# Turnings of the residual moved into the first tile of the next product, memory units moved ahead of them

**Profile.** How to read it: one execution, slowest core, us unless ns; L and a number is a source line. 1 busy time by engine, 2 the same in 40 slices (tenths; PEclk the granted TensorE clock), 3 DMA queues, 4 the chain that set the end, 5 groups by cost and what they waited for, 6 DMA issues and landing times. The chain is left out here.

```text
span 3358.3 us, 44573 instructions
## 1 busy us (share of the span) xinstructions
PE 2867.9 (85%) x17480; PEld 2252.9 (67%) x17480; DVE 2453.2 (73%) x4657; ACT 769.2 (23%) x1989; POOL 628.9 (19%) x520
## 2 busy tenths in 40 slices
PE   8999977777776988777777778998798999997898
PEld 8889843333332888433333327998687999997898
DVE  7455667777787976777777778877646878867786
ACT  4223212222221433122222222011323001023300
POOL 0000044444454000444444440000000000000000
PEclk9999998888888999888888989999889999999999
DMA  6454599999999534999999995655014666652464
GB/s 213 146 171 153 177 418 420 417 410 419 401 404 421 171 129 156 411 419 417 410 419 399 399 420 186 199 174 165 17 34 147 190 199 184 201 179 94 121 189 144
DMA packets 470273, 868.23 MB, mean 259 GB/s; under 512 B 18864, under 2 KB 398640, under 8 KB 402352
## 3 DMA queue, kind: packets, MB, share of 16 engines
q0 software_dynamic: 73728, 536.90, 38.7%
q1 hardware_dynamic: 396048, 328.24, 30.9%
q10 hardware_dynamic: 288, 0.24, 0.0%
HBM read 855.89 MB, written 9.44 MB: 258 GB/s over the span
## 5 line engine op out<-in xcount | busy, mean ns | idle before, releaser
L2746 PE MATMUL banks<-arena,arena 128*128 128x512 f32 x1744 | 919.3, 686 | 323.0 <-ACT arena L2821 323.0
L2746 PEld LDWEIGHTS banks<-arena,arena 128*128 128x128 f32 x1744 | 373.0, 221 | 850.9 <-issue 456.2
L2704 POOL DMA_INDIRECT arena<-in_peer_uv,arena x512 | 623.9, 1219 | 1321.8 <-PE banks L2746 663.8
L2979 DVE CUSTOM_DVE_ANT_0 arena<-arena,normed 128x1024 f32<-128x1024 f32 x512 | 625.8, 1223 | 244.9 <-DMA arena<-in_peer_uv,arena 236.9
L445 DVE TENSOR_TENSOR weight_ring_part<-weight_ring,weight_high_parts 128x2048 fp32r<-128x2048 f32 (+2 forms) x244 | 539.9, 2213 | 8.4
L3536 PE MATMUL banks<-normed_columns_part,weight_high_parts 128*128 128x256 f32 x1408 | 395.0, 281 | 2.9 <-DVE weight_ring_part L445 2.4
L3537 PE MATMUL banks<-normed_part,weight_high_parts 128*128 128x256 f32 x1408 | 392.7, 279 | 0.0
L3538 PE MATMUL banks<-normed_columns_part,weight_ring_part 128*128 128x256 f32 x1408 | 392.6, 279 | 0.0
L442 DVE CAST weight_high_parts<-weight_ring 128x2048 fp32r<-128x2048 f32 (+2 forms) x244 | 289.7, 1187 | 91.7 <-PE banks L859 75.0
L857 PE MATMUL banks<-weight_high_parts,arena_part 128*128 128x256 f32 x1200 | 337.0, 281 | 20.0 <-PEq L385 18.1
L859 PE MATMUL banks<-weight_high_parts,arena_part 128*128 128x256 f32 x1200 | 334.3, 279 | 0.0
(11 more groups left out here) (593 smaller groups left out, 4273.0 us busy)
## 6 DMA issues: line engine op xcount, KB each, us to landing
weight_ring<-in_ffn_w_gate SPq DMA_DIRECT2D x88, 512.0 KB, 3.7
weight_ring<-in_ffn_w_up SPq DMA_DIRECT2D x88, 512.0 KB, 4.8
weight_ring<-in_ev_w_in SPq DMA_DIRECT2D x33, 1024.0 KB, 5.3
weight_ring<-in_ffn_w_down SPq DMA_DIRECT2D x32, 1024.0 KB, 5.3
weight_ring<-in_od_w_in SPq DMA_DIRECT2D x23, 1024.0 KB, 5.3
weight_ring<-in_xa_wkv SPq DMA_DIRECT2D x16, 1024.0 KB, 5.5
weight_ring<-in_peer_wq SPq DMA_DIRECT2D x16, 1024.0 KB, 47.6
weight_ring<-in_ev_w_out SPq DMA_DIRECT2D x12, 1024.0 KB, 6.0
```

The source lines that it names most:

```text
L2704: pool.indirect_dma_start(out=ring[:, slot(i, s), :], out_offset=None, in_=table, in_offset=bass.IndirectOffsetOnAxis(ap=index[:, i % 2, s ...
L2746: mm = pe.matmul(k.ps[:, 2 * b + half, :], diag[:, g % 2, s, :], v, start=n == b * PEER_TOPK, stop=n == last_mixed[b])
L2979: dve.tensor_tensor_reduce(out=ring[:, here, 0:D], in0=ring[:, here, 0:D], in1=k.xn[:, i % NB, :], scale=1.0, scalar=0.0, op0=ALU.mult, op ...
```

**Timings so far.**

| what | value |
| --- | --- |
| time, median of 3 runs | 3367.76 us (3366.94 to 3369.46) |
| profiled execution: its own time | 3360.09 us |
| its span | 3358.3 us |
| mean granted clock of TensorE | 0.933 |
| PE busy | 2867.9 us, 85% |
| DVE busy | 2453.2 us, 73% |
| ACT busy | 769.2 us, 23% |
| L442 DVE, high part of a weight tile, mean | 1187 ns |
| L445 DVE, low part of a weight tile, mean | 2213 ns |
| PE idle before L680 (turnings), DVE residual L957 last | 23.5 us, 18 times |

**Task.**

```python
def second_block(x, mem, norm_g, ...):
    mem_n = rms_norm_2(mem, mem_norm_g)
    for l in range(DEPTH):
        ng = norm_g[l]
        h = swiglu(rms_norm_2(x, ng[0]), ffn_w_gate[l, 0], ffn_w_up[l, 0], ffn_w_down[l, 0])
        x = x + 0.5 * rms_norm_2(h, ng[1])
        h = rms_norm_2(x, ng[2])
        ...                                    # p = h @ w_in; two mixers; @ w_out
        x = x + rms_norm_2(h, ng[3])
        h = memory_xattn(rms_norm_2(x, ng[4]), mem_n, xa_wq[l], xa_wk[l], xa_wv[l], xa_wo[l])
        x = x + rms_norm_2(h, ng[5])
        h = swiglu(rms_norm_2(x, ng[6]), ffn_w_gate[l, 1], ffn_w_up[l, 1], ffn_w_down[l, 1])
        x = x + 0.5 * rms_norm_2(h, ng[7])
    return x
```

**Change tried.**

`land` no longer makes the turnings that were left at its end. The next product makes them in its first weight tile: `pair_ready` waits for a residual tile, turns it and waits for the parts of that pair of chunks, and the product then takes the pair for both column halves of the tile (12 matmuls) before the next pair. Landings with `post` leave all four turnings to it, the others the last one. In the landings with `fill`, two memory units instead of one (or none) stand ahead of the last weight tile, and the other two behind it, ahead of the turnings; none stands between them.

```diff
@@ -323,6 +323,7 @@
         self.stage = stage[:, :, :]
         self.kept = {}
         self.open, self.block = None, None
+        self.turned_first = KC // 2
         self.kept_memory = nc.dram_tensor("kept_memory", (P, KC, T), F32).ap()
         self.staged, self.late_stores = [[] for _ in range(STAGES)], {}
         self.late_out = [self.rw_turned, self.rw_rows, self.rw_grammed, self.rw_masked, self.rw_fed, self.rw_fed_kept]
@@ -392,10 +393,21 @@
         if signal.start:
             e.wait_ge(signal.sem, signal.start)
 
-    def column_ready(self, pe, c):
-
-        if c % 2 == 0:
-            pe.wait_ge(self.columns_split.sem, self.columns_split.start - KC + c + 2)
+    def pair_ready(self, pe, t):
+
+        if t >= self.turned_first:
+
+            pe.wait_ge(self.landed.sem, self.landed.start - (D // WIDTH - t - 1) * NB)
+            if t == 0:
+
+                pe.wait_ge(self.squared.sem, self.squared.start)
+            self.turn(pe, t)
+
+        pe.wait_ge(self.columns_split.sem, self.columns_split.start - KC + 2 * t + 2)
+        if t == KC // 2 - 1:
+
+            self.behind(pe, self.side_out)
+            self.turned_first = KC // 2
 
     def feed(self, sp, ahead=RING):
 
@@ -821,7 +833,7 @@
 
                             pe.wait_ge(self.squared.sem, self.squared.start + LATE_BANK + SIDE_BANKS)
                         self.multiply_side(pe, u0 + first, u0 + last, bank_at=LATE_BANK)
-                ahead = 1 if per > 1 else 0
+                ahead = 2
 
                 def first_tile(b, chunks, opens, closes):
                     w_high, w_low = self.weights(pe, first)
@@ -859,19 +871,9 @@
                                 mm = pe.matmul(bank(j, b), low[:, k, x], w_high[:, c, :], start=False, stop=k == kc - 1)
                             if t == per - 1 or b == NB - 1:
                                 mm.then_inc(self.produced.sem, 1)
-                beside(ahead, 3)
-                for j in range(tiles - 1 if post is None else 0, tiles if nxt is not None else 0):
-
-                    pe.wait_ge(self.landed.sem, self.landed.start + (j + 1) * NB)
-                    if post is not None:
-
-                        pe.wait_ge(self.squared.sem, self.squared.start + tiles * NB)
-                    self.turn(pe, j)
-                    if j == 1:
-                        beside(3, 4)
-                if fill is not None:
-
-                    pe.wait_ge(self.side_out.sem, s0 + 2)
+                beside(ahead, 4)
+                if nxt is not None:
+                    self.turned_first = tiles - 1 if post is None else 0
                 self.produced.adds((per + 1) * tiles)
 
             def tile_done(e, j, b):
@@ -906,7 +908,7 @@
                     act.activation(self.out_root, self.out_mean, ACT.Sqrt).then_inc(self.out_rooted.sem, 1)
                     for j in range(tiles if nxt is not None else 0):
                         self.keep_high(act, j, nxt, high_out)
-                        if j == 1 and fill is not None:
+                        if j == 0 and fill is not None:
                             self.keep_side(act, sides, bank_at=LATE_BANK)
 
             @block.vector
@@ -1025,14 +1027,26 @@
                         pe.wait_ge(self.evacuated.sem, self.evacuated.start + m - banks + 1)
                     w_high, w_low = self.weights(pe, first + i)
                     bank = self.ps[:, m % banks, 0:T]
-                    for c in range(kc):
-                        if fresh and m == 0:
-                            self.column_ready(pe, c)
+                    if fresh and m == 0:
+                        for c in range(kc):
+                            if c % 2 == 0:
+                                self.pair_ready(pe, c // 2)
+                            if c % 2:
+                                for n in range(tiles[0]):
+                                    w = slice(n * P, (n + 1) * P)
+                                    for x in (c - 1, c):
+                                        pe.matmul(self.ps[:, n, 0:T], w_high[:, x, w], high[:, x, :], start=x == 0, stop=False)
+                                        pe.matmul(self.ps[:, n, 0:T], w_high[:, x, w], low[:, x, :], start=False, stop=False)
+                                        mm = pe.matmul(self.ps[:, n, 0:T], w_low[:, x, w], high[:, x, :], start=False, stop=x == kc - 1)
+                                    if c == kc - 1:
+                                        mm.then_inc(self.produced.sem, 1)
+                    for c in range(0 if fresh and i == 0 else kc):
                         w = slice(j * P, (j + 1) * P)
                         pe.matmul(bank, w_high[:, c, w], high[:, c, :], start=c == 0, stop=False)
                         pe.matmul(bank, w_high[:, c, w], low[:, c, :], start=False, stop=False)
                         mm = pe.matmul(bank, w_low[:, c, w], high[:, c, :], start=False, stop=c == kc - 1)
-                    mm.then_inc(self.produced.sem, 1)
+                    if not (fresh and i == 0):
+                        mm.then_inc(self.produced.sem, 1)
                     if fresh and m == 1:
                         self.scale_tensor(pe)
 
@@ -1083,11 +1097,20 @@
 
                         pe.wait_ge(self.evacuated.sem, self.evacuated.start + max((j + 1) * NB - banks, 0))
                     w_high, w_low = self.weights(pe, first + j)
-                    for b in range(NB):
+                    if fresh and j == 0:
+                        for t in range(kc // 2):
+                            self.pair_ready(pe, t)
+                            for b in range(NB):
+                                bank, x = self.ps[:, b, 0:width], slice(b * P, (b + 1) * P)
+                                for c in (2 * t, 2 * t + 1):
+                                    pe.matmul(bank, high[:, c, x], w_high[:, c, :], start=c == 0, stop=False)
+                                    pe.matmul(bank, high[:, c, x], w_low[:, c, :], start=False, stop=False)
+                                    mm = pe.matmul(bank, low[:, c, x], w_high[:, c, :], start=False, stop=c == kc - 1)
+                                if t == kc // 2 - 1:
+                                    mm.then_inc(self.produced.sem, 1)
+                    for b in range(0 if fresh and j == 0 else NB):
                         bank, x = self.ps[:, (j * NB + b) % banks, 0:width], slice(b * P, (b + 1) * P)
                         for c in range(kc):
-                            if fresh and j == 0 and b == 0:
-                                self.column_ready(pe, c)
                             pe.matmul(bank, high[:, c, x], w_high[:, c, :], start=c == 0, stop=False)
                             pe.matmul(bank, high[:, c, x], w_low[:, c, :], start=False, stop=False)
                             mm = pe.matmul(bank, low[:, c, x], w_high[:, c, :], start=False, stop=c == kc - 1)
@@ -2715,8 +2738,8 @@
                 for j in range(2):
                     bank, w = k.ps[:, 4 + h % 2, j * T:(j + 1) * T], slice(j * P, (j + 1) * P)
                     for c in range(KC):
-                        if h == 0 and j == 0:
-                            k.column_ready(pe, c)
+                        if h == 0 and j == 0 and c % 2 == 0:
+                            k.pair_ready(pe, c // 2)
                         pe.matmul(bank, w_high[:, c, w], high_x[:, c, :], start=c == 0, stop=False)
                         pe.matmul(bank, w_high[:, c, w], low_x[:, c, :], start=False, stop=False)
                         mm = pe.matmul(bank, w_low[:, c, w], high_x[:, c, :], start=False, stop=c == KC - 1)
@@ -3529,14 +3552,24 @@
 
                     pe.wait_ge(k.evacuated.sem, k.evacuated.start + f + 1)
                 w_high, w_low = k.weights(pe, first + m // 2)
+                if m == 0:
+                    for t in range(KC // 2):
+                        k.pair_ready(pe, t)
+                        for n in range(2):
+                            bank, w = k.ps[:, n, 0:T], slice(n * P, (n + 1) * P)
+                            for c in (2 * t, 2 * t + 1):
+                                pe.matmul(bank, w_high[:, c, w], high[:, c, :], start=c == 0, stop=False)
+                                pe.matmul(bank, w_high[:, c, w], low[:, c, :], start=False, stop=False)
+                                mm = pe.matmul(bank, w_low[:, c, w], high[:, c, :], start=False, stop=c == KC - 1)
+                            if t == KC // 2 - 1:
+                                mm.then_inc(k.produced.sem, 1)
                 bank, w = k.ps[:, m % BANKS, 0:T], slice(m % 2 * P, (m % 2 + 1) * P)
-                for c in range(KC):
-                    if m == 0:
-                        k.column_ready(pe, c)
+                for c in range(KC if m > 1 else 0):
                     pe.matmul(bank, w_high[:, c, w], high[:, c, :], start=c == 0, stop=False)
                     pe.matmul(bank, w_high[:, c, w], low[:, c, :], start=False, stop=False)
```

(3 more changed lines are left out.)

**Forecast.** A chain through three engines (turning, high and low parts), not TensorE's work, was taken to bound the kernel where changed; 7 x 8.5 + 9 + 6, about 75 us at most, taken as 67, gave 3435 us, range 3408 to 3460.

**Effect.** Slower: a run takes 2.7% more time than it did.

The changed kernel took 3457.46 us (median of 4 runs, 3447.16 to 3460.16) against 3367.35 us (3366.12 to 3369.46): ratio 1.0266, 95% interval 1.0247 to 1.0284, or 90 us slower.

The account below looks back on a forecast made before the run.

Parts of the forecast that it names:

- The chain for one pair: Landings with a norm: turning to end of low part takes 2.4 us (higher clock) or 2.9 (lower), before twelve products.
- The end of a landing: Behind the last low part, VectorE splits a weight tile, 3.4 us, and makes the scales, about 1.2 us.
- The size of one landing: First turning to scale product, seven landings: 18.4 against 11.9 us or 24.0 against 13.5, so 6.5 to 10.5 us more.
- The moved memory units: Four landings with memory units: a unit of 1.8 us moves ahead of the last tile, two in one; some 9 us.
- The other four landings: The four landings without a norm behind them lose 1 to 2 us each, 6 us in the sum.
- The discount: Whole kernel: about 75 us at most taken as 67, since part may be hidden where stages wait for VectorE anyway.
- The way to the other side: At the turnings: early start over both column halves hides 23 us idle, chain proves short; 3350 us, chance of faster 0.05.

**Why the prediction was right, and which sizes it missed.**

The main cause of the 90 us: in the seven landings with a norm, every turning but the first stands in TensorE's order behind the twelve products of the pair before it, so the way of a pair through turning (four transposes of a residual tile on TensorE), high part (ScalarE) and low part (VectorE) overlaps with nothing. With only those turnings put back ahead of the first product the kernel took 3386.8 us instead of 3457.5, 70.7 us of the 90, and the seven stretches from first turning to scale product summed to 89.2 us instead of 161.1 (86.1 before). With each turning made one pair earlier, still in the product, it took 3394.0 us.

- **The chain for one pair.** The prediction put turning, high part and low part at 2.4 us at the higher clock and 2.9 at the lower, and added this to the products of the pair. The trace after has 2.99 us from turning to first product at the lower clock (3242.43 to 3245.42) and 2.51 at the higher (2241.16 to 2243.67). The mechanism and its terms were right. The readings were rounded down: the trace of the kernel before gives 2.97, 2.45 and, for twelve products, 1.46 us where the sum took 2.9, 2.4 and 1.4, which makes the sum 0.3 to 0.4 us a landing too small. The end of a landing, splitting a weight tile and making the scales, was put at 4.6 us and took 4.59 (3261.33 to 3265.92).
- **The size of one landing.** The forecast was 6.5 us more where the clock was at its higher level and 10.5 where it was not. Measured were 10.0 to 11.6 us in all seven. The step that failed is the clock: the prediction carried the higher level over to the four landings with memory units, where the granted clock before was 1.00, but after the change their stretches averaged 0.64 to 0.71; in the first of them it went down while the first pair was being multiplied. At both levels the sum was close: 24.0 us predicted at 1.2 GHz, 23.5 measured in the landing whose mean clock was 0.59 of full speed; 18.4 predicted at 2.4 GHz, 19.1 measured with the gaps filled by eight matmuls each, at 0.97 to 1.00. The filled gaps took 25.8 us off the seven stretches, from 161.1 to 135.3, so of the 75.0 us that they grew by, about a third is the clock and two thirds, 49.2 us, are the chain.
- **What TensorE did before the clock fell.** In the first of these landings it had multiplied memory units, made four transposes and stood idle for 1.91 us; matmuls then followed each other in 0.12 us until 2244.4 us and in 0.21 us from there. The Trainium skill, "TensorE: Matmul & The Clock Gate", section "A second HAM failure mode: psum-queue depth-cycling", says that frequent short idle times between groups of matmuls let the clock swing between its two levels and cost throughput. By that rule the trace agrees: idle times of 1.91 us ahead of each pair went with a clock of 0.59 to 0.71, and filling them brought 0.86 to 1.00.
- **The moved memory units.** About 9 us were forecast, for time ahead of the last weight tile; with that part alone the kernel took 3371.3 us, 4 us more by the medians and 7 by the ratio (interval 2 to 12 us), so the size is not refuted. The prediction left out what the trace of that kernel shows besides: without a memory unit between the turnings the granted clock of three of the four landings fell from 1.00 to 0.74 or 0.75, and the seven stretches grew by 6.0 us.
- **The other four landings.** 6 us were forecast for one turning that moves into the product; there it stands behind 36 products. That part alone cost 5 us (3375.2 against 3370.1 us), or 8 by the ratio. Taken out of the changed kernel it gave 13.6 us by the medians and 16.4 in the profiled executions, but 8.9 of these 16.4 lie in the seven stretches, which that edit doesn't touch. So 5 to 8 us is the better number, and the total of 6 us holds. Its spread was less even than forecast: the first of the four takes 3.5 us longer from the landing of its last tile to the scale product (10.7 against 7.2 us), where 1 to 2 us were put for each.
- **The discount.** The sum was 75 us and was cut to 67, because stages that wait for VectorE might hide some. Nothing of that kind was seen: the stretches alone grew by 75.0 us. The cut was wrong. The kernel grew by 90 us where 67 were forecast, and 3457.5 us lies only 2.5 us under the upper end of 3408 to 3460: the range held with little to spare.
- **The way to the other side** was an early product that hides the idle time at the turnings. That idle time did shrink, from 29.4 us (23.5 in the landings with a norm, 5.9 in the others) to 9.9, but at the price of 62.4 us of waits for low parts. Even with one turning ahead, where no such wait was longer than 1.5 us, the time is 27 us above the one before: the scales come from VectorE behind the last low part and a weight tile, and an earlier product only waits for them.

The parts measured one by one, 71 + 4 + 5 us, make 80 of 90 us by the medians; by the ratios they are 70 + 7 + 8, or 86 of 90. The last 4 to 10 us stay open. Intervals some 10 us wide on each part, and runs of one kernel that spread by 16 us (3357.9 to 3374.1 us for the kernel before), leave no way to tell them from noise.

**What to carry to other kernels.**

When a producer on one engine feeds a consumer on the same engine through two others, put the next producer ahead of the consumer's wait, not behind its work: one step of lookahead took 63 us off here. Before moving work earlier, look for what ends the stretch. Here it was VectorE's chain from last low part to scales, which no earlier product can shorten.

**What was not expected of the hardware.**

The clock fell with idle times as short as 1.91 us. In the first of the seven landings TensorE had been busy without a pause until then, and some 30 of the 48 products of the first tile followed each other in 0.21 us instead of 0.12. In the kernel before, moving the memory unit that stood between the turnings to ahead of them was enough to lower it from 1.00 to about 0.75 in three landings. Filling the gaps with matmuls whose results nobody reads made the changed kernel 16 us faster. The granted clock of one and the same stretch also differed between runs of kernels that are alike there: 0.64 and 0.76 in one landing, which took 2.2 us less at the higher value, and 0.71 and 0.91 in another, which took 3.8 us less.
